# Moving the use of eight modulation chunks among the last slots of a gather loop (8 cores, Trainium2)

**Profiler page.** How to read it: one execution, slowest core, us unless ns; L and a number is a source line. 1 busy time by engine, 2 the same in 40 slices (tenths; PEclk the granted TensorE clock), 3 DMA queues, 4 the chain that set the end, 5 groups by cost and what they waited for, 6 DMA issues and landing times.

```text
span 703.9 us, 6962 instructions; the slowest of 8 cores (699.4 to 703.9 us)
## 1 busy us (share of the span) xinstructions
PE 478.4 (68%) x2498; PEld 169.3 (24%) x2498; DVE 269.0 (38%) x584; ACT 132.9 (19%) x438; POOL 112.4 (16%) x147
## 2 busy tenths in 40 slices
PE   2679985765932656776676856777896663776774
PEld 1134321321421111221121211222333331332221
DVE  1025980213198222322223322422293228544343
ACT  3001132402011101111111111212216112212212
POOL 1000050000011211222122212210003003223320
PEclk9999998767765666677665866686887666665555
DMA  8999999999999999999999999995999999999993
GB/s 262 338 339 338 329 346 339 341 341 335 337 342 335 341 339 332 334 337 344 343 328 338 340 343 340 329 336 209 312 338 344 342 345 319 342 336 344 338 330 133
DMA packets 32289, 230.14 MB, mean 327 GB/s; under 512 B 3712, under 2 KB 3968, under 8 KB 4480
## 3 DMA queue, kind: packets, MB, share of 16 engines
q1 hardware_dynamic: 18576, 131.14, 54.9%
q0 software_dynamic: 13680, 98.57, 41.7%
HBM read 229.56 MB, written 0.13 MB: 326 GB/s over the span
## 4 chain that ended last, share of the span: by engine, by line
DMA 63%; PE 20%; DVE 7%; issue 3%; ACT 3%; SPq 2%; DVEq 1%; POOL 1%; ACTq 0%; POOLq 0%
DMA gather<-in_experts,idx 39%; DMA ring<-in_weights 22%; PE ps L901 12%; PE ps L1057 4%; DVE product L819 2%; DMA gather<-in_experts,idx_single 2%; PE ps L870 1%; SPq L340 1%; PE ps L916 1%; ACT wz L557 1%; PE ps L1039 1%; POOL gather L414 1%; ACT acts L550 1%; DVE red L604 0%; PE ps L989 0%
## 5 line engine op out<-in xcount | busy, mean ns | idle before, releaser
L819 DVE SCALAR_TENSOR_TENSOR product<-gather,ps 128x1024 f32<-128x1024 f32 x94 | 114.8, 1221 | 235.8 <-DMA gather<-in_experts,idx 223.0
L1057 PE MATMUL ps<-gather,wz 128*32 128x256 f32 (+1 forms) x504 | 128.1, 722 | 107.8 <-ACT wz L557 107.5
L901 PE MATMUL ps<-ring,gather 128*32 128x256 f32 (+2 forms) x768 | 156.3, 592 | 24.9 <-DMA ring<-in_weights 13.7
L414 POOL DMA_INDIRECT gather<-in_experts,idx x93 | 87.3, 939 | 396.4 <-PE ps L1057 253.4
L1039 PE MATMUL ps<-h_rows,sel 128*128 128x512 f32 x188 | 93.2, 590 | 0.0
L870 PE MATMUL ps<-ring,c_act 128*32 128x256 f32 x768 | 74.2, 527 | 15.7 <-DMA ring<-in_weights 15.6
L901 PEld LDWEIGHTS ps<-ring,gather 128*32 128x32 f32 (+2 forms) x768 | 54.4, 149 | 114.8 <-issue 86.2
L550 ACT ACTIVATE acts<-dots 128x1 f32<-128x1 f32 x94 | 19.1, 203 | 291.6 <-DVE product L819 291.6
L1057 PEld LDWEIGHTS ps<-gather,wz 128*32 128x32 f32 (+1 forms) x504 | 21.4, 151 | 161.1 <-ACT wz L557 158.0
L1039 PEld LDWEIGHTS ps<-h_rows,sel 128*128 128x128 f32 x188 | 39.5, 261 | 83.9 <-issue 63.9
L473 ACT ACTIVATE rows_sb<-ps 128x512 f32<-128x512 f32 (+2 forms) x22 | 12.7, 578 | 174.7 <-PE ps L901 169.0
(11 more groups left out here) (125 smaller groups left out, 217.7 us busy)
## 6 DMA issues: line engine op xcount, KB each, us to landing
ring<-in_weights SPq DMA_DIRECT2D x124, 1024.0 KB, 32.7
gather<-in_experts,idx POOLq DMA_INDIRECT x93, 17.6
vecs<-in_vectors SPq DMA_DIRECT2D x1, 400.0 KB, 3.5
x_t<-in_x SPq DMA_DIRECT2D x1, 376.0 KB, 3.8
inv<-in_inv SPq DMA_DIRECT2D x1, 128.0 KB, 5.0
out_x<-gather SPq DMA_DIRECT2D x1, 128.0 KB, 1.9
mask<-in_mask SPq DMA_DIRECT2D x1, 47.0 KB, 4.1
gather<-in_experts,idx_single POOLq DMA_INDIRECT x2, 14.9
```

The lines of the kernel that those rows point to most:

```text
L414: pool.indirect_dma_start(gather[:, n % GBUF, :], None, experts[l][:, :], bass.IndirectOffsetOnAxis(ap=idx[:, half, pair:pair + 1], axis=0 ...
L819: dve.scalar_tensor_tensor(product[:, 0, :].rearrange("p (b n) -> p b n", b=2), gather[:, n % GBUF, 0:D].rearrange("p (b n) -> p b n", b=2 ...
L901: last = pe.matmul(ps[part * count:(part + 1) * count, bank, 0:width], src[:, k, at_:at_ + count], ring[:, slot, w:w + width], start=(k == 0),
L1057: last = pe.matmul(ps[q * s:(q + 1) * s, V_BANK, 0:width], wz[:, n % NWZ, 63 - col:63 - col + s], gather[:, n % GBUF, D + q * width:D + (q ...
```

**Timings so far.**

| | us |
|---|---|
| median of 3 runs | 704.14 (702.74 to 704.43) |
| profiled execution, its own time | 705.92 |
| its span, slowest core (core 6) | 703.9 |
| spans of all cores | 699.4 to 703.9 |

**Computes.**

```python
for l in range(DEPTH):                                  # 2 layers
    mod = silu(c) @ ada_w[l] + ada_b[l]                 # 1024 x 6144
    sh1, sc1, g1, sh2, sc2, g2 = split(mod, 6)
    h = modulate(rmsnorm(x, norm1_g[l]), sh1, sc1)
    z = h @ w_in[l] + b_in[l]                           # 1024 x 5120: GLU, pool, two gates
    ...
    x = x + g1 * (y @ w_out[l] + b_out[l])
    h = modulate(rmsnorm(x, norm2_g[l]), sh2, sc2)
    x = x + g2 * peer(h, wq[l], keys[l], u_tab[l], v_tab[l])
# peer: 8 heads x top 16 of 16384 experts per token,
#   act = gelu(u_tab[expert] . h);  out = sum(softmax_weight * act * v_tab[expert])
return rmsnorm(x, final_g)
```

**Modification.** Of the eight chunks of batch 6, TAIL[0] is now used ahead of slot 59's matmuls, TAIL[1] and TAIL[2] ahead of slot 60's, TAIL[3] and TAIL[4] ahead of slot 61's. Each of these stands behind the broadcast for the following slot and ahead of the wait for the slot's weights. TAIL[5] moves from behind turn(0, PEER_SUM) to ahead of it. TAIL[6] and TAIL[7] stay ahead of and behind the mean. Slots 55 and 57 have no step any more. The order of the eight chunks, the loads, and the programs of the other engines are as before.

```diff
@@ -316,8 +316,7 @@
         TAIL = [(1, "ada", v, k) for _, v in BATCHES[6] for k in range(STEPS)]
-        for i, chunk in zip((55, 57, 59, 60, 61), TAIL):
-            ADA_STEP[0][i] = chunk
+        TAIL_AT = {59: TAIL[0:1], 60: TAIL[1:3], 61: TAIL[3:5]}
@@ -1047,6 +1046,9 @@
                         broadcast(i + 1)
                     if i in ADA_TURN[l]:
                         ada_turn(ADA_TURN[l][i])
+                    if l == 0:
+                        for chunk in TAIL_AT.get(i, ()):
+                            ada_step(chunk)
 
                     pe.wait_ge(wz_ready, n + 1)
@@ -1060,9 +1062,9 @@
                     last.then_inc(v_mm, 1)
                     if i in ADA_STEP[l]:
                         ada_step(ADA_STEP[l][i])
-                turn(l, PEER_SUM)
                 if l == 0:
                     ada_step(TAIL[5])
+                turn(l, PEER_SUM)
             mean_of(DEPTH * 4 + 1, OWN)
```

**Estimate beforehand.** DMA was taken to pace the stage, with a hole after layer 0's last gathers. Its loss falls from 7.0 to 2.7 us, less 1.2 for slow loads: 3.1 gained, 704.1-3.1 = 701.0 us; range 698.4 to 704.4.

**Outcome.** New time over old: 0.9976, so close to no change.

The changed kernel took 702.37 us (median of 15 runs, 700.86 to 704.06), the kernel before 704.23 us (15 runs, 702.12 to 705.86). The ratio is 0.9976, with a 95% interval of 0.9966 to 0.9986: 1.9 us by the medians, clear of no change but under 0.3%. Two later sets gave 0.9984 (0.9963 to 1.0005) and 0.9976 (0.9961 to 0.9992). The time lies inside the range of the prediction (698.4 to 704.4), but 0.4 us above the band of the forecast itself (699.0 to 702.0, chance 0.53) and in the band of rival A (702.0 to 704.5, chance 0.28). The gain is some six tenths of the 3.1 us that were forecast, and with 0.24% it is less than the 0.3% that was given a chance of 0.61.

What follows compares the result with a forecast made beforehand.

Steps and rivals of the forecast that it cites:

- rival A: The hole only moves: engines empty at 473, loads then follow slowly, 4.0 us apart; no change, 703.4 us, chance 0.28.
- What bounds the kernel: The stage is paced by DMA, with a hole between layer 0's last gathers and the weight loads.
- (a): Slots 55 and 57 lose their steps: two loads leave the last gathers, the last landing 6.2 us earlier, at 478.2.
- (b): One step ahead of slot 59's matmuls: 0.2 us waited, first load at 474.1, 10 us later than before.
- (c): Two steps each ahead of slots 60 and 61: slot 61 at 482.4, 2.2 us late, still 4.7 us before 487.13.
- (d): One step ahead of the turn, one instead of two after it: worth zero; without cover 1.26 us.
- (e): DMA behind the last gathers: loss falls from 7.0 to 2.7 us, less 1.2 for slow loads; gain 3.1 us.
- the loss before the change: On core 6 from 478 to 496 us: 208 GB/s moved against 340, a loss of 7.0 us.
- (f): Other cores: core 7 gains some 2 us; core 6 at 700.8, or one near it, still sets the time.
- B: Slower: gathers 60 and 61 come no sooner, since engines lag on their own gather work; 707.2 us, chance 0.11.
- C: Steps under waits keep the clock up, loads flow at 3.1 us, hole under a microsecond; 698.0 by median, chance 0.08.

Runs made afterwards that it cites:

- the placing from 58: The changed kernel with its first chunk ahead of slot 58 instead of 59, second ahead of 59, two ahead of 60, one ahead of 61: 700.40 us, ratio 0.9951.

**Why the prediction came out as it did.**

**What bounds the kernel**: right, and now shown. Holding the loads back until the loop's end cost 4.1 us of the mean core with TensorE's order untouched, and two loads less brought 6.3 for 6.0.

**(a)** Right. The last gather lands 15.1 us after its issue at 462.3, at 477.4, for a forecast of 478.2 and under 18 us. But that alone brings nothing, as the run with the steps behind the matmuls shows; it only opens the engines for loads that must then be there.

**(b), (c), (d)** Right in place, and in price but for the clock. The first load goes at 474.0 on core 4 for 474.1; the matmuls of slot 59 wait for nothing of the step; slot 61's stand at 480.55 for 482.4, earlier since steps and matmuls took some 1.0 and 1.1 us each at a granted clock of 1.00 from 472 on. The turn's step was not tried by itself.

**(e)** The hole that is left was sized well: 2.7 us empty and 1.2 of slow loads make 3.9 us, and the mean of eight cores lost 3.5 us from 464 to 510 (core 4, at 313 GB/s, 3.7). The dip on core 4 (0.47 at 472 to 476) is where the prediction had it, and Q1's wait ended at 578.5 for 581.6, the 3 us that it named, in this one pair of executions. The loads came 3.6 us apart for 3.4, which by its own list is a sign of failure, though it is worth only 0.8 us here. **The term that was mis-sized is the loss before the change, 7.0 us.** I read it off core 6 of one execution. It is the largest of the eight in that execution (279 GB/s from 464 to 510, where core 4 has 307), and core 6 was the slowest in part for that reason: cores 6, 0, 1 and 4 of that execution moved 279, 286, 290 and 307 GB/s there, and their spans are 703.9, 703.4, 703.0 and 699.4 us. The mean of the eight in that same execution is 245 GB/s from 478 to 496, a loss of 5.0 us by the formula of the prediction, which would leave 5.0-3.9 = 1.1 us of gain. That is less than was measured, since the stretch was too short as well: from 464 to 510 core 6 lost 8.2 us and the mean core 6.1. Over this longer stretch the three profiles of the kernel before give 6.1, 6.6 and 4.9 us, the three of the changed kernel 3.5, 4.7 and 2.1. That is a difference of 2.4 us in the mean, worth 2.1 at 0.86 and 1.7 at 0.7; measured are 1.5 and 2.0 us of the mean core, and 1.9 us by the medians of the first 15 runs.

**(f)** Wrong, and the same fault seen from the other side: "core 6 or one near it still sets the time". Which core is last changes from execution to execution, and in the profile of the changed kernel it is core 4, which had the smallest hole before. That another core sets the end was the prediction's other sign of failure, and it came. A gain that is read off the slowest core alone is too large, since that core is picked for its bad luck.

**Rivals.** A was in part right: the first pair of loads lands 4.5 us apart. Its price of 2.4 us was too high, 0.8 is what 3.6 for 3.4 comes to, and its 703.4 lies 1.0 us above the measured time, 701.0 1.4 below. That the time fell into A's band, and so into the range, is not the work of A's mechanism: most of the missing gain is the loss before the change, which was taken too large. B did not happen: the lag of the last gathers went with the loads beside them. Its rule of the two slower DMA engines, which the Trainium skill gives (DMA: Bandwidth & Descriptors, Latency and other measured facts), is neither borne out nor refuted by it: the views do not tell the engines apart, but some 6 us of the 21.2 went with the weight loads. C did not happen either, though one half of it did: the matmuls of slots 59 to 61 ran at the full clock on core 4, in 1.08 us each at a granted clock of 1.00, after TensorE had been busy all of 468 to 472. That agrees with the Trainium skill's rule (TensorE: Matmul & The Clock Gate, Part 1), by which activity restores the full clock. What the clock paid by itself no run shows: the first load went at 474.0, where it was forecast at the slower speed.

What stays open: why 1 us of hole is worth only 0.86 us of the core on one chip and 0.7 on another (each hole is that of a single execution, and repeats of one kernel differ by up to 2.6 us), and whether the last 1.0 to 1.4 us lost in the placing from 58 can be had.

**What to carry to other kernels.**

Where a ring of buffers feeds a stage that DMA paces, a step that uses up a buffer is also the trigger of the next load: place it by when the DMA engines run dry, not by what it costs its own engine. Too late leaves a hole ahead, too early puts the load beside transfers that would have filled the engines anyway and leaves a hole behind, so try the slot before and the slot after. On many cores, read what a stage loses as the mean of all cores and of more than one execution.

**What the runs showed of the hardware.**

Weight loads that are alone on the engines do not fill them from the start: one lands 5.0 us after its issue where its data takes 3.1, and the second of a row 4.5 to 4.8 us after the first, before they settle at 3.2 to 3.4. One chip of the four ran the same kernel at 715.6 us where the others took 703.9 to 706.3; it moved 334 GB/s from 150 to 440 us and the others 338 or 339.
